# One wait per PSUM bank, two cross key pieces cut in halves, and the rows' norm in two DVE steps

**Trace summary.** One profiled execution on the slowest core, in us unless ns is written; L12 is line 12 of the kernel. 1 busy time (PEld: TensorE's weight loads), 2 busy tenths in 40 slices (PEclk: granted clock), 3 DMA queues, 4 the chain that ended last, 5 costly groups with the idle time before them and its releaser, 6 DMA issues.

```text
span 1739.2 us, 24691 instructions
## 1 busy us (share of the span) xinstructions
PE 1684.6 (97%) x9603; PEld 1467.3 (84%) x9603; DVE 1336.8 (77%) x1146; ACT 1033.8 (59%) x907; POOL 36.7 (2%) x73
## 2 busy tenths in 40 slices
PE   7999999999999999899999999999999999999995
PEld 7998989999989889788888888888888888888884
DVE  5856647444578565699998898898888998988984
ACT  5543444343345344377777677777677777776771
POOL 3000000000010000000000000000000000000000
PEclk9999999999999999999999999999999999999998
DMA  8534545655555235389999999999899999999982
GB/s 274 168 120 146 170 124 192 193 182 189 171 178 170 99 121 170 122 318 395 393 381 385 343 348 375 366 359 384 313 375 376 341 386 343 345 375 375 337 329 98
DMA packets 242653, 470.83 MB, mean 271 GB/s; under 512 B 9666, under 2 KB 85540, under 8 KB 242580
## 3 DMA queue, kind: packets, MB, share of 16 engines
q1 hardware_dynamic: 240244, 462.03, 74.5%
q0 software_dynamic: 2336, 7.78, 1.5%
HBM read 468.60 MB, written 1.06 MB: 270 GB/s over the span
## 4 chain that ended last, share of the span: by engine, by line
PE 93%; DVE 3%; ACT 2%; DMA 1%; issue 1%; POOL 0%; DVEq 0%; SPq 0%
PE PS L852 16%; PE PS L853 16%; PE PS L854 16%; PE PS L1324 12%; PE PS L1325 12%; PE PS L1329 12%; PE PS L848 2%; PE PS L1309 1%; DMA RAW<-in_w_in_dram 1%; PE PS L1166 1%; PE PS L1115 1%; PE PS L1367 1%; PE PS L1154 1%; DVE SPL L1844 1%; ACT SPH L1537 1%
## 5 line engine op out<-in xcount | busy, mean ns | idle before, releaser
L1844 DVE TENSOR_TENSOR SPL<-RAW,SPH 128x2048 fp32r<-128x2048 f32 (+2 forms) x105 | 233.9, 2230 | 164.7 <-ACT SPH L1537 164.3
L1324 PE MATMUL PS<-SPH,XGH 128*128 128x512 f32 x672 | 267.0, 397 | 0.0
L1325 PE MATMUL PS<-SPL,XGH 128*128 128x512 f32 x672 | 262.2, 390 | 0.0
L1537 ACT ACTIVATE SPH<-RAW 128x2048 fp32r<-128x2048 f32 (+2 forms) x105 | 195.5, 1863 | 94.5 <-PE PS L854 81.7
L852 PE MATMUL PS<-XTH,SPH 128*128 128x256 f32 x816 | 232.5, 285 | 4.5 <-ACT QK L1603 1.8
L853 PE MATMUL PS<-XTL,SPH 128*128 128x256 f32 x816 | 231.5, 284 | 0.0
L854 PE MATMUL PS<-XTH,SPL 128*128 128x256 f32 x816 | 231.5, 284 | 0.0
L1329 PE MATMUL PS<-SPH,XGL 128*128 128x512 f32 x672 | 180.1, 390 | 0.0
L852 PEld LDWEIGHTS PS<-XTH,SPH 128*128 128x128 f32 x816 | 157.2, 193 | 6.8 <-issue 2.1
L853 PEld LDWEIGHTS PS<-XTL,SPH 128*128 128x128 f32 x816 | 157.3, 193 | 0.4
L854 PEld LDWEIGHTS PS<-XTH,SPL 128*128 128x128 f32 x816 | 157.2, 193 | 0.0
(11 more groups left out here) (291 smaller groups left out, 3543.4 us busy)
## 6 DMA issues: line engine op xcount, KB each, us to landing
R1a_flat<-in_moe_w_dram SPq DMA_DIRECT2D x56, 1024.0 KB, 7.3
R1b_flat<-in_moe_w_dram SPq DMA_DIRECT2D x56, 1024.0 KB, 7.4
R3a_flat<-in_moe_w_dram SPq DMA_DIRECT2D x56, 1024.0 KB, 6.9
R3b<-in_moe_w_dram SPq DMA_DIRECT2D x56, 1024.0 KB, 7.4
R2a<-in_moe_w_dram SPq DMA_DIRECT2D x56, 1024.0 KB, 7.4
R2b<-in_moe_w_dram SPq DMA_DIRECT2D x56, 1024.0 KB, 7.6
RAW<-in_ffn_w_dram SPq DMA_DIRECT2D x33, 1024.0 KB, 5.3
RAW<-in_w_in_dram SPq DMA_DIRECT2D x28, 1024.0 KB, 5.4
```

Source lines behind the costliest of these rows:

```text
L1324: mm(dst, XGH[:, t, s], WH[:, i, :], start=(t == 0), stop=False)
L1325: mm(dst, XGH[:, t, s], WL[:, i, :], start=False, stop=False)
L1537: return a.activation(dst, src, ACT.Copy)
L1844: return v.tensor_tensor(dst, src, hi, ALU.subtract)
```

**Timings so far.**

| what | value |
|---|---|
| time, median of 3 runs | 1740.32 us (1740.18 to 1745.09) |
| the profiled execution's own time | 1741.3 us |
| its span | 1739.2 us |
| PE busy | 1684.6 us (97%) |
| DVE busy | 1336.8 us (77%) |
| ACT busy | 1033.8 us (59%) |
| DMA, mean over the span | 271 GB/s |
| chain that ended last | PE 93%, DVE 3%, ACT 2%, DMA 1%, issue 1% |

**Task.**

```python
def reference(...):
    h = x
    for l in range(DEPTH):                                   # DEPTH = 2
        mix = _hybrid_mixer(h, w_in[l], ...)
        h = _layer_norm(ALPHA * h + mix, ln1_g[l], ln1_b[l])
        xa = _mem_cross_attention(h, mem, xattn_wq[l], xattn_wk[l], xattn_wv[l], xattn_wo[l])
        h = _layer_norm(ALPHA * h + xa, ln2_g[l], ln2_b[l])
        if l % 2 == 0:
            f = _swiglu(h, ffn_w1[l // 2], ffn_w3[l // 2], ffn_w2[l // 2])
        else:
            f = _moe(h, moe_router[l // 2], moe_w1[l // 2], moe_w3[l // 2], moe_w2[l // 2])
        h = _layer_norm(ALPHA * h + f, ln3_g[l], ln3_b[l])
    return h

# in _diff_attention (heads A): o is divided by its root mean square per head
    o = o * lax.rsqrt(jnp.mean(jnp.square(o), axis=-1, keepdims=True) + RMS_EPS)
# in _mem_cross_attention: the keys depend on the memory alone
    k = (mem @ wk).reshape(b, -1, H_X, DH_X)
```

**Modification.** Each tile now has its PSUM bank in a table, and TensorE waits for the last tile of the same bank. The banks 6 and 7 alternate among the tiles that use them. The pieces KX2 and KX3 of layer 1 are each computed as two halves of 24 multiplications; the names with "+" are the second halves. The second half of KX2 moves from the feed-forward to before KX3, the second half of KX3 to behind HT3. DVE splits the piece KI after the norm of layer 0's end and not before it, and the piece QI0 at KX3+. The scaling of heads A's rows becomes a step of its own ("rms"). A few steps of the plans change places, and two waits of TensorE for taken tiles are placed later.

```diff
-    ("tile", "VA0", "a"), ("tile", "TA1", "v"), ("tile", "TA2", "a"),
+    ("tile", "TA1", "v"), ("tile", "VA0", "a"), ("tile", "TA2", "a"),
...
-    ("tile", "KX0", "a"), ("tile", "TB0", "a"), ("tile", "TC0", "v"),
+    ("tile", "KX0", "a"), ("rms", 0), ("tile", "TB0", "a"), ("tile", "TC0", "v"), ("rms", 1),
...
 PLANS[1] = [
-    ("tile", "KX3", "a"),
+    ("tile", "KX2+", "a"), ("tile", "KX3", "a"),
     ("tile", "HT0", "a"), ("tile", "HT1", "v"), ("tile", "HT2", "a"), ("tile", "HT3", "v"),
-    ("tile", "KI", "v"), ("tile", "QI0", "a"), ("tile", "WI", "v"), ("tile", "QI1", "a"),
+    ("tile", "KX3+", "a"),
+    ("tile", "KI", "v"), ("tile", "QI0", "a"), ("tile", "QI1", "a"), ("tile", "WI", "v"),
...
-    ("tile", "VB", "a"), ("tile", "TA1", "v"), ("tile", "TA2", "a"),
+    ("tile", "TA1", "v"), ("tile", "VB", "a"), ("tile", "TA2", "a"),
...
-    ("tile", "TB0", "a"), ("tile", "TC0", "v"),
-    ("tile", "TB1", "a"), ("tile", "TB2", "v"), ("tile", "TC1", "a"), ("tile", "TC2", "v"),
+    ("tile", "TB0", "a"), ("tile", "TC0", "v"), ("rms", 0),
+    ("tile", "TB1", "a"), ("tile", "TB2", "v"), ("tile", "TC1", "a"), ("tile", "TC2", "v"), ("rms", 1),
...
+FOUR = {"TC1": 4, "YA1": 4, "TX2": 4, "HX2": 4, "HT2": 4, "HF2": 4,
+        "TC2": 5, "YB1": 5, "TX3": 5, "HX3": 5, "HT3": 5, "HF3": 5}
+BANK = {}
+for tile in TILES:
+    if tile in (("HT2", 0), ("HT3", 0)):
+        BANK[tile] = 5 if tile[0] == "HT2" else 0
+    elif tile[0] in FOUR and tile not in (("HF2", 1), ("HF3", 1)):
+        BANK[tile] = FOUR[tile[0]]
+    else:
+        BANK[tile] = 6 + sum(b >= 6 for b in BANK.values()) % 2
+EARLIER = {tile: [t for t in TILES[:i] if BANK[t] == BANK[tile]][-1:] for i, tile in enumerate(TILES)}
...
             def begin(name, layer):
 
-                i = TILE_NO[name, layer]
-                if i >= 2:
-                    taken(*TILES[i - 2])
+                for tile in EARLIER[name, layer]:
+                    taken(*tile)
                 return tile_bank(name, layer)
...
-                for m in range(2):
+                halves = [1] if name[-1] == "+" else [0] if ends(name, layer) != name else [0, 1]
+                for m in halves:
...
-                    for name in ("QI0", "QI1"):
-                        taken(name, layer)
+                    taken("QI0", layer)
...
+                    if b == 1 and h == H_IDX // 2:
+                        taken("QI1", layer)
...
-                    taken("KA0", layer)
-                    taken("KA1", layer)
                 group_free(group, layer)
                 ...
+                if b == 0:
+                    taken("KA0", layer)
+                    taken("KA1", layer)
...
-                o.link(v.tensor_reduce(ss[:], sq, AX, ALU.add))
-                v.tensor_scalar(ss[:], ss[:], 1.0 / DV_A, RMS_EPS, ALU.mult, ALU.add).then_inc(var_ready.sem, 1)
+                o.link(v.tensor_reduce(ss[:, b, :], sq, AX, ALU.add))
+                v.tensor_scalar(ss[:, b, :], ss[:, b, :], 1.0 / DV_A, RMS_EPS, ALU.mult, ALU.add
+                                ).then_inc(var_ready.sem, 1)
+
+            def scale_rows(b, layer):
+
+                rows = N[:, b, 0:512].rearrange("p (h d) -> p h d", h=H_A)
                 rstd_ready.wait(dve, layer, 1 + b)
-                o.link(v.tensor_tensor(rows, rows, rms[:].rearrange("p (h u) -> p h u", u=1)
+                o.link(v.tensor_tensor(rows, rows, rms[:, b, :].rearrange("p (h u) -> p h u", u=1)
                                        .to_broadcast([P, H_A, DV_A]), ALU.mult))
...
                 split(BEGINS[2])
-                split(BEGINS[2] + 1)
                 for b in range(TB):
...
                 for b in range(TB):
                     normalise(H, b, 2, layer)
+                split(BEGINS[2] + 1)
```

More of the change, by code:

```diff
@@ L160 @@
 TILE_NO = {tile: i for i, tile in enumerate(TILES)}
-LAST = {x[1]: "v" if x[2] == "s" else x[2] for x in PLAN if x[0] == "tile"}
+FOUR = {"TC1": 4, "YA1": 4, "TX2": 4, "HX2": 4, "HT2": 4, "HF2": 4,
[9 more added lines that the diff above has]
+EARLIER = {tile: [t for t in TILES[:i] if BANK[t] == BANK[tile]][-1:] for i, tile in enumerate(TILES)}
+LAST = {x[1]: "v" if x[2] == "s" else x[2] for x in PLAN + PLANS[1] if x[0] == "tile"}
 TAKEN_NO = {tile: sum(LAST[t[0]] == LAST[tile[0]] for t in TILES[:i + 1]) for i, tile in enumerate(TILES)}
@@ L174, in pieces_of @@
     return [(x[1], layer + (x[0] == "ahead")) if x[0] != "acc" else (f"{x[1]}{x[2]}", layer) for x in plan
-            if x[0] == "acc" or x[0] in ("tile", "ahead") and x[1][0] in "QKV"]
+            if x[0] == "acc" or x[0] in ("tile", "ahead") and x[1][0] in "QKV" and x[1][-1] != "+"]
 PIECES = [pieces_of(PLANS[0], 0), pieces_of(INNER, 0), pieces_of(PLANS[1], 1)]
@@ L231, in hybrid_encoder, with ends @@
     PIECE_OF = {g: piece for piece, g in PIECE_NO.items()}
+    def ends(name, layer):
+        return f"{name}+" if (f"{name}+", layer) in TILE_NO else name
+    REFILL = {(ends(name, layer) if (name, layer) != ("KX2", 1) else name, layer): g
+              for (name, layer), g in PIECE_NO.items()}
     ALL = BEGINS[2] + len(PIECES[2])
@@ L305, in hybrid_encoder @@
         mix = sb("mix", [P, 4])
-        ss = sb("ss", [P, 4])
-        rms = sb("rms", [P, 4])
+        ss = sb("ss", [P, TB, 4])
+        rms = sb("rms", [P, TB, 4])
         wi_turned = PT[:, 0:SEQ]
@@ L370, in tile_bank @@
         def tile_bank(name, layer):
[L371 to L375, removed]
+            return PS[:, BANK[name, layer], :]
         R1 = {"a": VN, "b": KX}
@@ L582, in used @@
                 else:
-                    eng.wait_ge(tile_ready, TILE_NO[name, layer] + 1)
+                    eng.wait_ge(tile_ready, TILE_NO[ends(name, layer), layer] + 1)
                 return
@@ L615, in by_half @@
             return ap.rearrange("p (t n) -> p t n", t=KT // 2)
-        def first_bank(k):
-            return PS[:, (6, 7, 5, 0)[k], :]
         def by_rows(ap):
@@ L835, in _ @@
                     if i == 0:
-                        to_rstd(1, layer, ss[:], rms[:], 4)
-                        to_rstd(2, layer, ss[:], rms[:], 4)
+                        to_rstd(1, layer, ss[:, 0, :], rms[:, 0, :], 4)
+                        to_rstd(2, layer, ss[:, 1, :], rms[:, 1, :], 4)
                     for b in range(TB):
@@ L901, in turned_rows @@
                 k = int(name[2])
-                bank = first_bank(k) if name[:2] == "HT" and layer == 0 else begin(name, layer)
+                bank = begin(name, layer)
                 for b in range(TB):
@@ L1108, in scores_x @@
                 if b == 0:
-                    taken("KX3", layer)
+                    taken(ends("KX3", layer), layer)
                 group_free(f"X{b}", layer)
@@ L1180, in tile @@
                 kind, i = name[:2], int(name[-1]) if name[-1].isdigit() else 0
-                g = PIECE_NO.get((name, layer))
+                g = PIECE_NO.get((name.rstrip("+"), layer))
                 if kind in ("HT", "HX", "HF"):
@@ L1265, in down @@
                     last.then_inc(ffn_down, 1)
+                taken("HF2", 0)
                 g = FIRST_FFN
@@ L1491, in destination @@
                 return VN[:, :, 256 * i:256 * (i + 1)], two
+            if name[-1] == "+" or ends(name, layer) != name:
+                i = 2 * int(name[2]) + (name[-1] == "+")
+                return KX[:, i, :], bank[:, (i % 2) * SEQ:(i % 2 + 1) * SEQ]
             if kind == "KX":
@@ L1563, in first_rows @@
                     act.wait_ge(tile_ready, TILE_NO[f"HT{k}", 0] + 1)
-                    high(turned_places(f"HT{k}")[0], first_bank(k)).then_inc(part_hi.sem, 1)
+                    high(turned_places(f"HT{k}")[0], tile_bank(f"HT{k}", 0)).then_inc(part_hi.sem, 1)
                 act.sem_inc(tile_taken["a"], 2)
@@ L1871, in first_rows @@
                     hi, lo = turned_places(f"HT{k}")
-                    low(lo, first_bank(k), hi).then_inc(turned_lo.sem, 1)
+                    low(lo, tile_bank(f"HT{k}", 0), hi).then_inc(turned_lo.sem, 1)
                 dve.sem_inc(tile_taken["v"], 2)
@@ L2132, in body @@
                     piece = (f"{name}{step[2]}", layer) if kind == "acc" else (name, layer + (kind == "ahead"))
-                    if piece in PIECE_NO:
-                        g = PIECE_NO[piece] + SLOTS - 1
+                    if piece in REFILL:
+                        g = REFILL[piece] + SLOTS - 1
                         if g < ALL:
@@ L2161, in body @@
                             take_low(name, layer)
+                    elif kind == "rms":
+                        scale_rows(name, layer)
                     elif kind == "select":
```

**Effect.** Run time went down by 1.3%.

The changed kernel takes 1720.53 us (median of 4 executions, 1719.7 to 1721.32), against 1740.25 us of the kernel before on the same chip (1739.92 to 1745.09): 19.7 us less. The ratio is 0.9872, with a 95% interval of 0.9849 to 0.9894. The profiled execution has a span of 1718.9 us, 20.3 us less than before.

A forecast was written before the change was run, and what follows sets the result against it. TensorE was taken to bound the kernel, busy 1684.6 of 1739.2 us. Gains of 3.4 + 3.5 + 2 = 8.9 us were to bring 1740.3 us to about 1731.5 us, range 1726 to 1737 us.

The forecast's parts named there:

- That TensorE bounds the kernel, and that gains come only from what it idles ahead of the experts: Whole kernel: TensorE busy 1684.6 of 1739.2 us; only its idle time or lower clock before 740 us can be won.
- The hole at the start of layer 1: From 486 us, TensorE idles 1.7 us and loses 1.7 us by clock; half a key piece fills it: 3.4 us.
- The hole behind the values of heads A: Layer 1, 600 to 605 us: 2.35 us idle, 1.15 us clock; taking GpSimd's wait and scaling off the chain wins 3.5 us.
- The small waits: Both layers: transposes wait 1.8, 1.3 and 1.2 us for tiles ACT takes; those from another bank's tile go, 2 of 4.3 us.
- The way to the other side: Later KI and QI0 splits and later scaling delay ring refills, stalling TensorE some 8 us more: 1748 us; slower has chance 0.06.

**Why the prediction was wrong.**

The main cause of the 19.7 us is the wait for the own bank: put alone into the kernel before it gave 8.7 us, and undone in the changed kernel it cost 10.4 us. The forecast was 1731.5 us, 8.8 us less than before, and gave this wait 2 us. The kernel takes 1720.53 us, 11.0 us less than forecast.

- **That TensorE bounds the kernel, and that gains come only from what it idles ahead of the experts:** right. All stretches that shrank lie there, and the experts gave back 1.8 us. "Only what it idles" was too narrow, though: TensorE's busy time fell by 7.1 us with the same 9603 matmuls. The granted clock explains about 1.8 us of that: its mean rose from 0.9912 to 0.9922 of full speed, so what it falls short of full speed came to 15.3 us of the span before and 13.4 us of the span after. The rest, 5.3 us, is what vanished waits cost beyond their idle time, by this estimate: 23 fewer waits in the list, each with the 0.23 us that a short wait cost beside its idle time in a round of transposes, make 5.3 us. Of the Trainium skill, the page "Perfetto Trace Analysis", section "Identifying the Most-Contended Engine", says that matmul busy time is a poor measure of how near a kernel is to its limit, since matmuls are pipelined. The trace agrees that it is a poor measure: 1684.6 us busy became 1677.5 us for the same work. But the section says that pipelined instructions look smaller in a trace, and here the busy time around waits came out too large.
- **The hole at the start of layer 1, 3.4 us:** a half of a key piece was to fill it. The mechanism was right. With only the halves and the two-step norm put into the kernel before, the feed-forward and the start of layer 1 took 3.0 us less. In the whole change this stretch gained 5.7 us, since the waits of the banks and the moved steps act there too: undone, they made it 1.1 and 1.5 us longer. The 3.4 us were idle time and clock, 1.7 us each. With the halves undone in the changed kernel 2.3 us of idle time came back without the clock, and cost 2.1 us.
- **The hole behind the values of heads A, 3.5 us:** GpSimd's root and the scaling were to leave the chain. This was right in mechanism and near in size. The kernel before with only the halves and the two-step norm gained 3.0 us there; the whole change 3.7 us. With the norm alone back in one step, the hole came back with 2.2 us and, in the profiled execution, with 13.6 us at half clock behind it; the four executions took from 1722.3 to 1729.0 us.
- **The small waits, 2 of 4.3 us: the step that failed.** This was the forecast's only term for the wait for the own bank, and it measured 8.7 us alone. It took three rows of the list of waits, all of transposes that waited for a tile that ACT takes. Those three did fall by 1.7 us in the changed kernel, but that is luck: with the banks' waits alone they fell by 0.4 us only, and most of the rest, 1.5 us, came from TA1's new place in the order. The waits that the banks do remove stand in five other rows, with DVE or ACT as the releaser and with a projection waiting in one; they show 5.2 us before and none after, and 4.6 us of them came back with the banks' waits undone. In a round of four tiles in four different banks, the wait for the tile two places back stopped TensorE two or three times more than needed. Five such rounds fell from 18.2 to 11.5 us, and in three of them the gain was 1.4 us a round where the idle time fell by 0.7 us. So the term was too small twice over: by rows left out, and by reading a wait's cost as its idle time.
- **The moved waits and the changed orders: no term at all.** The forecast had no price for waiting for QI1, KA0 and KA1 only where they are read, nor for TA1 and WI in other places. Undone alone in the changed kernel, they cost 5.1 us. They were not put alone into the kernel before.
- **The way to the other side,** later splits and a later scaling that starve TensorE: it did not happen. With halves and norm alone the kernel was 4.6 us faster, and the two waits of projections for a weight split take 1.4 us in the changed kernel, as they did before. What was given back came from the clock at the start of the experts: in the changed kernel it cost 6.9 us there, against 5.1 us before.

What stays open: whether the longer stretch at half clock at the start of the experts is caused by the change or by when TensorE arrives there. It came in the changed kernel, with halves and norm alone, and with the moves undone, but not with the banks alone, nor with banks, halves or norm undone; each of these is one profiled execution.

**What to carry to other kernels.**

Where tiles lie in more than two PSUM banks, wait for the last tile of the same bank and not for a fixed number of tiles back; to find what that is worth, count the places in the timeline where a run of short transposes breaks, and price each break by the start of the next work in an unbroken run (here 0.47 us), not by its idle time (0.24 us). Put a wait directly ahead of the first instruction that needs it, with independent work before it. When a change acts on every tile, go through all rows of the list of waits ahead of the next stage, whoever the releaser is, and name for each the wait in the code that it is: a row that shrinks can belong to another part of the change.

**What the runs showed of the hardware.**

- Sixteen transposes of 128x128 in four groups with waits between took 3.53 us, the same with one wait 2.13 us, while the idle time fell by 0.71 us only. So half of what each of these short waits of TensorE cost stands in the profile as busy time.
- A hole of 2 to 3 us is followed by a lower clock in some executions and not in others. With the norm in one step again, two executions of the same kernel took about 1723 us and two about 1729 us; in the profiled one of 1729 us the clock was at half for some 13.6 us behind the hole. Of 14 executions of the kernel before on another chip, five took 1747.0 to 1749.38 us at a mean granted clock of 0.986 to 0.988, and nine 1739.97 to 1742.41 us at 0.991 to 0.993. With both holes closed, ten executions of the run with halves and norm alone beside them lay between 1735.87 and 1738.08 us. That closing the holes took away this spread is likely but not shown: with the banks alone both holes were open, and its five executions lay between 1730.03 and 1733.09 us.
- In the run with the banks' waits undone, the clock fell for 3.4 us in layer 0 (0.66 of full speed over 5 us), behind the first waits of a round of transposes that has 1.57 us of them. The kernel before has the same waits there and kept its clock (1.00).
